# Last attention pair and merge: the first gate half and the last three modulation strips change places

## The edit

The strip multiplies on TensorE in the last pair are gone, with their rows, their turning, and the extra loads. In their place TensorE multiplies gate half 0 (its two tiles, `first_gate`), tile 0 around the second dual's turning, tile 1 behind the third dual's turning. Half 1 is rounded and its remainder formed in the same pair, and the loads of halves 1 and 2 are issued one pair earlier. The merge begins with half 1. The three strips are formed there by VectorE (`LastStrips`): six half-strip loads of 1 MB alternate between two tiles, the first of them the tile of `x` (after its store) and the other one half of `merged`; VectorE makes one strip behind the division of each of halves 2, 3 and 4, ahead of that step's time steps; TensorE sums over the partitions ahead of the merge's last half, and ScalarE copies the sums. The gate's PSUM banks are shifted by one.

```diff
+def gate_bank(c):
+
+    return (c + KD - 1) % KD
...
-                st, half = (j, 0) if i == final else (j // 2, j % 2)
+                st, half = j // 2, j % 2
...
-                        halves.load(sp, 0)
-                    if i == final - 1 and j >= MOD_SLOTS:
-                        st = j - MOD_SLOTS
-                        sp.dma_start(late[st], half_strip(final, st, 1)).then_inc(s[f"late_loaded{st}"], 16)
-                    if MOD_SLOTS <= MOD_HALVES * i + j < MOD_HALVES * final + MOD_SLOTS:
+                        for n in range(3):
+                            halves.load(sp, n)
+                    if MOD_SLOTS <= MOD_HALVES * i + j < MOD_HALVES * final:
                         load_mod(MOD_HALVES * i + j)
-            sp.wait_ge(s["late_used"], 1)
-            halves.load(sp, 1)
-            halves.load(sp, 2)
-            sp.wait_ge(s["mod_summed"], pairs)
+            sp.wait_ge(s["mod_used"], MOD_HALVES * final)
             halves.load(sp, 3)
...
-            def sum_late(half, mine):
+            def first_gate(f, mine):
+                bank = gate_bank(f)
+                pe.wait_ge(halves.low_done, 1)
                 for kk in mine:
-                    for st in range(MOD_STRIPS):
-                        if kk == 0 and half == 1:
-                            pe.wait_ge(s[f"late_loaded{st}"], 16)
-                        elif kk == 0:
-                            pe.wait_ge(s[f"mod_loaded{st}"], 16 * (MOD_HALVES * final // MOD_SLOTS + 1))
-                        w = late[st] if half == 1 else mod_w[st]
-                        mm = pe.matmul(ps[st * GROUP:(st + 1) * GROUP, 7, :], silu_wide[:, half * MOD_KD + kk, :], w[:, kk, :],
-                                       start=(half == 1 and kk == 0), stop=(half == 0 and kk == MOD_KD - 1))
-                if kk == MOD_KD - 1:
-                    mm.then_inc(s["late_used" if half == 1 else "mod_summed"], 1)
+                    for n, (w, x) in enumerate(((0, 0), (0, 1), (1, 0))):
+                        mm = pe.matmul(ps[:, bank, :], halves.parts[:, 0, w, kk, f * P:(f + 1) * P], k.hp[:, x, kk, :], start=(kk == 0 and n == 0),
+                                       stop=(kk == KD - 1 and n == 2))
+                if f == 1 and kk == KD - 1:
+                    mm.then_inc(halves.half_used, 1)
...
-                    if i == final and 1 <= b < 3:
-                        if b == 1:
-                            pe.wait_ge(s["silu_wide"], KD)
-                        sum_late(2 - b, range(MOD_KD // 2))
+                    if i == final and b == 1:
+                        first_gate(0, range(KD // 2))
                     turn(i, b)
                     if i + 1 < pairs and b < 3:
                         project(i + 1, b, KD // 2, KD)
-                    if i == final and 1 <= b < 3:
-                        sum_late(2 - b, range(MOD_KD // 2, MOD_KD))
+                    if i == final and b == 1:
+                        first_gate(0, range(KD // 2, KD))
+                    if i == final and b == 2:
+                        first_gate(1, range(KD))
                     weigh(i, b)
                     if i > 0 and b == 0:
                         turn_mod(i - 1)
-            pe.wait_ge(s["turned_copied"], UNITS * pairs)
-            turn_mod(final)
...
-            for kk in range(KD):
-                act.activation(silu_wide[:, kk, :], k.ones[:, 0:GROUP], ACT.Copy, scale=k.silu_c[:, 1, kk:kk + 1]).then_inc(s["silu_wide"], 1)
...
-                    if i == final and b == 2:
-                        copy_rows(final)
-            copy_mod(final)
+                    if i == final and b == 1:
+                        halves.high(act, 1)
...
-                    elif b == 0:
-                        halves.low(dve, 0)
+                    elif b < 2:
+                        halves.low(dve, b)
...
+class LastStrips:
+    N, FIRST, AT = 3, 3, 48 + 96 - 3 * FT
+    def __init__(self, k, s, merged):
+        self.k, self.s, self.w = k, s, k.ins["mod_ffn_w_2"][1]
+        self.HK = KD // 2
+        self.ring = (k.x[:, 0:self.HK, :], merged[:, 0:self.HK, :])
+        self.acc = k.x[:, self.HK:self.HK + self.N, :]
+    def load(self, sp, m):
+        s, HK = self.s, self.HK
+        if m == 0:
+            sp.wait_ge(self.k.x_stored, 16)
+        if m >= 2:
+            sp.wait_ge(s["last_used"], m - 1)
+        src = columns(self.w[m % 2 * HK * P:(m % 2 + 1) * HK * P, :], (self.FIRST + m // 2) * STRIP)
+        sp.dma_start(self.ring[m % 2], src).then_inc(s[f"last_loaded{m % 2}"], 16)
+    def matvec(self, dve, st):
+        s, HK = self.s, self.HK
+        acc = self.acc[:, st, :]
+        step = Steps(dve, s["last_step"], (KD - 2) * st)
+        for kk in range(KD):
+            w, by = self.ring[kk // HK][:, kk % HK, :], self.k.silu_c[:, 1, kk:kk + 1]
+            if kk % HK == 0:
+                dve.wait_ge(s[f"last_loaded{kk // HK}"], 16 * (st + 1))
+            if kk == 0:
+                ins = dve.tensor_scalar(acc, w, by, None, ALU.mult)
+            else:
+                ins = dve.scalar_tensor_tensor(out=acc, in0=w, scalar=by, in1=acc, op0=ALU.mult, op1=ALU.add)
+            if kk % HK < HK - 1:
+                step(ins)
+            else:
+                ins.then_inc(s["last_used"], 1)
+                dve.wait_ge(s["last_used"], 2 * st + kk // HK + 1)
+    def sums(self, pe, bank):
+        s = self.s
+        pe.wait_ge(s["last_used"], 2 * self.N)
+        for st in range(self.N):
+            for f in range(FT):
+                mm = pe.matmul(self.k.ps[:, bank, st * FT + f:st * FT + f + 1], self.acc[:, st, f * P:(f + 1) * P], self.k.ones[:, 0:1],
+                               start=True, stop=True)
+        mm.then_inc(s["last_summed"], 1)
+    def copy(self, act, bank):
+        s = self.s
+        act.wait_ge(s["last_summed"], 1)
+        act.activation(self.k.mod[:, self.AT:self.AT + self.N * FT], self.k.ps[:, bank, 0:self.N * FT], ACT.Copy).then_inc(s["last_copied"], 1)
...
-    done = 2 if last else 0
+    done = 2 if last else 1
+    bank = (lambda c: c) if last else gate_bank
+    SUMS_BANK = gate_bank(KD - 1)
...
             if not last:
                 sp.dma_start(k.x_store, k.x[:].rearrange("p k t -> p (k t)")).then_inc(k.x_stored, 16)
+                ada_last.load(sp, 1)
+                ada_last.load(sp, 0)
             for n in range(N):
                 if n + 6 < N + 4:
                     halves.load(sp, base + n + 6)
+                if not last and n < ada_last.N - 1:
+                    ada_last.load(sp, 2 * n + 2)
+                    ada_last.load(sp, 2 * n + 3)
                 if last and n in STRIP_AT[:-1]:
                     load_strip(STRIP_AT.index(n) + 1)
                 if last and n == PER:
...
                     pe.wait_ge(s["gate_ready"], KD)
                     ada.sums(pe, 0)
                     pe.wait_ge(s["ada_copied"], 1)
+                if not last and n == 2 * PER - 1:
+                    pe.wait_ge(s["gate_ready"], KD)
+                    ada_last.sums(pe, SUMS_BANK)
+                    pe.wait_ge(s["last_copied"], 1)
                 if phase == 1:
                     pe.wait_ge(s["gate_ready"], HT * (n % PER + 1))
-                halves.products(pe, base + n, k.hp if phase == 0 else parts, [ps[:, c, :] for c in tiles(n)], start=(phase <= 1),
+                halves.products(pe, base + n, k.hp if phase == 0 else parts, [ps[:, bank(c), :] for c in tiles(n)], start=(phase <= 1),
                                 stop=(phase in (0, phases - 1)),
                                 arriving=(s["x_low"], KD * (phase - 1)) if n % PER == 0 and phase > 0 else None)
             if last:
...
                     act.activation(parts[:, 0, kk], x[:, (phase - 1) * KD + kk, :], ACT.Copy).then_inc(s["x_high"], 1)
 
             if not last:
-                halves.high(act, base + 1)
                 high(1)
             for n in range(N):
                 turn = n % PER == PER - 1 and n + 1 < N and (last or n >= PER)
...
                 if n < PER:
                     act.wait_ge(halves.half_used, base + n + 1)
                     for c in tiles(n):
-                        act.activation(gate[:, c, :], ps[:, c, :], ACT.Sigmoid).then_inc(s["gate_ready"], 1)
+                        act.activation(gate[:, c, :], ps[:, bank(c), :], ACT.Sigmoid).then_inc(s["gate_ready"], 1)
                 if last and n == PER + 2:
                     ada.copy(act, 0)
+                if not last and n == PER + 2:
+                    ada_last.copy(act, SUMS_BANK)
                 if not last and n == 0:
                     act.wait_ge(k.small_loaded, 32)
                     act.activation(k.a_log[:], k.a_log[:], ACT.Exp).then_inc(s["dt_act"], 1)
...
                     ins.then_inc(s["dt_summed"], 1)
 
             if not last:
-                halves.low(dve, base + 1)
                 low(1)
             for n in range(N):
```

(26 more changed lines are left out.)

## The program it belongs to

```python
# first block, mixer
proj = h @ w_in                       # q, k, v, forget, pool, ssm and three gate parts
y_att = forgetting_attention(q, k, v, log_f) @ w_attn_o      # 16 heads of 64
gates = jax.nn.sigmoid(gate_raw)
merged = gates[:, :, 0] * y_att + gates[:, :, 1] * y_pool + gates[:, :, 2] * y_ssm
# second block
cs = jax.nn.silu(c)
def modulation(cs, w, b):             # w: (1024, 3072), for mix and ffn of two layers
    m = cs @ w + b
    shift, scale, gate = jnp.split(m, 3, axis=-1)
```

## Where the time went without the edit

| | before |
|---|---|
| median of 3 runs | 2659.36 us (2658.84 to 2659.95) |
| span of the profiled execution | 2654.8 us |
| mean granted TensorE clock | 0.975 |
| PE busy | 2503.1 us (94%) |
| PEld busy | 1989.2 us (75%) |
| DVE busy | 1729.9 us (65%) |
| ACT busy | 1139.0 us (43%) |
| last attention pair | about 282 to 307 us of the span |
| merge behind it | about 307 to 396 us |

### Its profile

One profiled execution on the slowest core, in us unless ns is written; L12 is line 12 of the kernel. 1 busy time (PEld: TensorE's weight loads), 2 busy tenths in 40 slices (PEclk: granted clock), 3 DMA queues, 4 the chain that ended last, 5 costly groups with the idle time before them and its releaser, 6 DMA issues. The chain is left out here.

```text
span 2654.8 us, 33834 instructions
## 1 busy us (share of the span) xinstructions
PE 2503.1 (94%) x13321; PEld 1989.2 (75%) x13321; DVE 1729.9 (65%) x2508; ACT 1139.0 (43%) x1641; POOL 63.4 (2%) x166
## 2 busy tenths in 40 slices
PE   7999899999989999899988899999999989999998
PEld 5666578777767877788875457888888877788886
DVE  4899545588875666899965565677766664632435
ACT  5444422255564235688853344522324253531323
POOL 0000000000000001000001000000000000000000
PEclk9999999999999988999999999999999899999999
DMA  7887727333235734999962203234332423233321
GB/s 263 264 284 270 245 82 276 91 104 95 80 104 191 257 61 167 355 420 419 417 250 92 78 27 104 80 119 135 111 111 77 127 87 121 65 107 98 95 80 32
DMA packets 299502, 427.44 MB, mean 161 GB/s; under 512 B 27690, under 2 KB 213533, under 8 KB 289488
## 3 DMA queue, kind: packets, MB, share of 16 engines
q1 hardware_dynamic: 289424, 395.13, 43.4%
q0 software_dynamic: 5392, 20.97, 2.0%
q10 hardware_dynamic: 4528, 9.18, 0.9%
HBM read 384.11 MB, written 41.14 MB: 160 GB/s over the span
## 5 line engine op out<-in xcount | busy, mean ns | idle before, releaser
L3724 PE MATMUL banks<-big,late_parts 128*128 128x512 f32 x1920 | 443.0, 393 | 5.9 <-PEq L151 3.8
L3724 PEld LDWEIGHTS banks<-big,late_parts 128*128 128x128 f32 x1920 | 363.3, 189 | 84.1 <-issue 6.1
L3724 PE MATMUL banks<-h_parts_second,late_parts 128*128 128x512 f32 x1440 | 331.1, 390 | 4.7 <-DVE h_parts_second L3936 4.7
L3724 PEld LDWEIGHTS banks<-h_parts_second,late_parts 128*128 128x128 f32 x1440 | 271.0, 188 | 61.2 <-issue 5.1
L3912 DVE TENSOR_TENSOR late_parts<-w_second,late_parts 128x2048 fp32r<-128x2048 f32 x69 | 158.1, 2292 | 218.7 <-ACT late_parts L3797 218.5
L2379 DVE TENSOR_TENSOR expert_parts<-w,expert_parts 128x2048 fp32r<-128x2048 f32 x102 | 232.7, 2288 | 21.7 <-ACT expert_parts L2375 20.8
L3797 ACT ACTIVATE late_parts<-w_second 128x2048 fp32r<-128x2048 f32 x69 | 132.0, 1914 | 255.9 <-PE banks L3724 255.9
L1344 PE MATMUL banks<-h_parts,ssm_parts 128*128 128x512 f32 x960 | 229.0, 396 | 0.8 <-DVE ssm_parts L1611 0.4
L2375 ACT ACTIVATE expert_parts<-w 128x2048 fp32r<-128x2048 f32 x102 | 194.8, 1916 | 60.6 <-PE banks L2386 54.7
L1344 PEld LDWEIGHTS banks<-h_parts,ssm_parts 128*128 128x128 f32 x960 | 178.5, 188 | 43.3 <-issue 6.4
L2386 PE MATMUL banks<-expert_parts,expert_xt 128*128 128x512 f32 x816 | 192.4, 395 | 4.0 <-DVE expert_xt L2367 4.0
(11 more groups left out here) (703 smaller groups left out, 3851.2 us busy)
## 6 DMA issues: line engine op xcount, KB each, us to landing
w_second<-in_mlp_w_dram SPq DMA_DIRECT2D x64, 1024.0 KB, 5.2
w<-in_w_exp_gate_dram SPq DMA_DIRECT2D x34, 1024.0 KB, 9.6
w<-in_w_exp_up_dram SPq DMA_DIRECT2D x34, 1024.0 KB, 9.4
w<-in_w_exp_down_dram SPq DMA_DIRECT2D x34, 1024.0 KB, 9.2
w<-in_w_in_dram SPq DMA_DIRECT2D x64, 512.0 KB, 4.6
w<-in_mod_mix_w_dram SPq DMA_DIRECT2D x24, 1024.0 KB, 5.1
w<-in_mod_ffn_w_dram SPq DMA_DIRECT2D x23, 1024.0 KB, 5.9
w<-in_w_in_dram SPq DMA_DIRECT2D x16, 1024.0 KB, 5.7
```

The source lines that it names most:

```text
L3724: mm = pe.matmul(ps[:, bank(n, f), :], w_part(n, w)[:, kk, f * P:(f + 1) * P], x[:, v, kk, :], start=(first_chunk(n) and kk == 0 and j == ...
```

## Forecast, written ahead of the run

TensorE was taken to bound both changing stages. Terms: -5 (last pair and one half less), +15 stall, +2 half clock, +2 sums, together +14 us: 2673 us, slower, range 2665 to 2681.

## Measured

Change in run time: +0.94%.

| | before | after |
|---|---|---|
| median | 2659.65 us (2658.84 to 2661.39, 4 runs) | 2683.38 us (2681.85 to 2689.07, 4 runs) |
| ratio | | 1.0094 (95% interval 1.0082 to 1.0106) |
| span of the profiled execution | 2654.8 us | 2680.1 us |
| mean granted TensorE clock | 0.975 | 0.970 |

The changed kernel is slower by 23.7 us. The direction was forecast, the size (+14 us, at most 2681 us) was too small.

What follows compares the result with a forecast made beforehand.

Steps and rivals of the forecast that it cites:

- The stall: Merge: TensorE wants half 3 at S+22 (S is the merge's first multiply), but it is ready at S+37: 15 us idle.
- The half clock behind the stall: Merge, after TensorE's wait for half 3: perhaps 2 us lost at half clock.
- The step that failed: Ahead of the last pair: the prediction gave no term for issuing the loads of halves 1 and 2 earlier.
- The sums ahead of the last half: Merge: they stop TensorE for about 2 us, until ScalarE has rounded that half and copied them.
- The last pair: Last attention pair: 10 us of strip multiplies removed; 11 of gate multiplies, 2.5 half clock, 2 idle added; ends 6 us later.
- One half less: Merge: TensorE multiplies one weight half fewer, 11.0 us each; with the last pair's 6 us this gives -5 us.

## Review

### Why the prediction had the direction right and the size too small

**The main cause.** The changed kernel took 2683.38 us against 2659.65. The largest loss is in the merge, and its mechanism was named in the prediction: VectorE's first modulation strip stands ahead of the remainder of gate half 3, and its load must wait until the input `x`, whose tile it overwrites, has been stored. TensorE stood idle 14.5 us ahead of half 3, and that half then took 13.7 us instead of 10.9, at a granted clock of 0.56 in its first seven microseconds. With the store moved into the attention stage, and nothing else changed, the idle time was 6.5 us, the merge took 92.9 us instead of 100.6, though VectorE had the same work, and the kernel 2678.67 us; with the strips left out (and the loads of gate halves 1 and 2 issued later) the merge had no idle time and took 78.5 us, and the kernel 2655.43 us, 2.9 us less than before (ratio 0.9987, 95% interval 0.9977 to 0.9998). The clock's part: the Trainium skill, in "TensorE: Matmul & The Clock Gate" § "What's actually happening", says that the clock is gated by how busy TensorE has lately been, and this trace agrees: 0.61 in the idle stretch, 0.56 in the seven microseconds behind it, 1.00 after that. One place does not fit it so plainly: from 399 to 403 us the profile has TensorE busy 3.73 us, and the clock behind it was 0.57.

**The stall, predicted 15 us, measured 14.5.** The links of this chain came within a microsecond of the forecast: the store issued 3.8 us behind the merge's first multiply (4.6 predicted), strip started at 23.7 us (24), exponent done at 32.3 us (32), half 3 multiplied from 36.5 us (37). With the time steps put ahead of the strip the idle time was 11.2 us, so ScalarE's wait for them cost at least 3.2 us of it. The half clock behind the stall (1.2 GHz, the lower of TensorE's two granted levels), predicted at 2 us, measured 2.8.

**The step that failed: the loads of halves 1 and 2, put at nothing.** The sum priced what the change removes from and adds to the last pair and the merge, and nothing ahead of them: I took the last pair as beginning when it did before. It began 6.4 us later. The change issues 2 MB of gate weights in the last pair but one ahead of that pair's own strips; VectorE waited 6.9 us for a strip (1.2 before), TensorE 5.8 us for the softmax steps behind that strip (0.2 before), and the granted clock was 0.57 in the four microseconds after. With these two loads issued behind the strips, the same bytes, VectorE's wait was 1.4 us, TensorE's was gone, and the kernel took 2677.26 us, 6.1 us less and inside the range that had been given (2665 to 2681). With that order and the early store together it took 2670.31 us. The Trainium skill, "DMA: Bandwidth & Descriptors" § "Queues, rings and completion order", says that an issuing engine's descriptors are consumed in ring order on each DMA engine; the trace agrees, in that a strip with three gate halves ahead of it landed late and the same strip with one ahead did not.

**The sums ahead of the last half, predicted 2 us, measured 4.9.** TensorE spent 3.0 us on the one-column multiplies (24 in the records) and the wait for ScalarE's copy. Behind them the last half took 12.8 us instead of 10.9, at a clock of 0.57 from 403 to 407 us. I had priced the stop and not the clock behind it. That the one-column multiplies are what let the clock fall was not tested by itself.

**The last pair, predicted +6 us, measured +3.2.** The idle 2 us ahead of the third dual's turning came (1.9 us). But the first twelve gate multiplies took 4.4 us, 1.4 us more than at full clock and not 2.5; and before, the products of queries and keys just ahead had also run at half clock (1.65 us for four, 0.92 after), which I had not credited.

**One half less, predicted -11 us, measured -10.9.**

**What stays open.** Up to the pool stage the traces account for 20.8 us of the 23.7 us, by parts: 6.4, 3.2, -10.9, 14.5, 2.8 and 4.9. The rest, 3 us by the medians and 4.5 by the profiles, arises in stages whose code the change does not touch. Five kernels that were made from the changed one (loads late, store early, both, strips left out, time steps first) lose 2.3 to 11.6 us there by their profiles, most where the store is early; a second profile of the kernel before moved by 2 to 4 us at single places and ended 1.1 us longer. Part is the spread of one execution to the next; TensorE's wait for the gathered rows of the expert stage is a part that seems not to be: 5.4 us in the changed kernel and 4.6 to 5.4 in the five made from it, against 3.5 and 3.6 in the two profiles of before. It is there without the strips too (4.6 us), so the strips alone do not bring it; its cause was not tried. The medians of the single edits rest on four runs each that spread over 4 to 7 us, so the waits in the traces carry this account more than the medians do.

### What to carry to other kernels

When work moves to an idle engine, follow what that engine does next for the bottleneck: three strips of 6 us fit between VectorE's subtractions by their length, and still cost TensorE 14.5 us, because the first of them waited in VectorE's own order for a store and a load. A tile borrowed from data that must first be saved carries the save's time (13.6 us here) into the chain; start the save in an earlier stage. And look at each load that a change moves earlier: ask which loads it is now in front of, not only whether it comes in time for its own user.

### What the runs showed of the hardware that was not expected

- From 399 to 403 us TensorE was busy 3.73 us, mostly with multiplies of one column, and the granted clock was 0.57 in the four microseconds behind them, 1.00 before and after; the last half took 1.9 us longer. In the four variants with these multiplies it took 12.5 to 13.9 us. What made the clock fall was not tested by itself.
- Two 1 MB loads more in front of a load delayed it by about 5.3 us (VectorE's strip started at 260.9 instead of 255.6 us), at a mean of 399 GB/s between 250 and 267 us (403 in the kernel before), which is about the time that 2 MB take at that rate.
- An idle stretch of 6.3 to 6.5 us ahead of half 3 cost as much as 1.8 to 1.9 us in the half behind it (12.65 and 12.77 us instead of 10.9); those of 11.2 to 14.5 us cost 2.8 to 3.0.
